# ScalarE issues the relative-bias transfers of layer 0's projection, and the expert loop's first rows are issued quarter by quarter

## The chip, the cores and the metric

The kernel runs on all 8 cores of one Trainium2 chip. Five cores (0 to 4) each own a share of the 256 latent tokens, three (5 to 7) a share of the 128 context tokens; all eight run the same instruction stream on different data, and no core waits for another. The metric is device time in microseconds (us) of the slowest core, as the median of several executions.

## The reference, cut to what matters

Two trunk layers over a context and over latents; each layer mixes tokens and then retrieves experts.

```
h = rms_norm(x, norm1) * (1 + sc1) + sh1
qa, ka, va, qb, kb, vb, gb, qc, kc, vc, mg = split_proj(h @ w_in_l)        # ONE projection, 8192 columns
oc = neighbourhood_attn(qc, kc, vc, c_nk, c_nv, nab_l)
#    s = q.k * scale + bias[h, row offset, column offset]   (learned relative bias, gathered per query and key)
x  = x + g1 * merge_out(mg, oa, ob, oc, wbr_l, wout_l)
h2 = rms_norm(x, norm2) * (1 + sc2) + sh2
# PEER, per token t and head: the best 16 of 128*128 experts by product keys
g  = softmax(top scores)
a  = gelu(einsum('thkd,td->thk', u_tab[ids], h2))
x  = x + g2 * einsum('thk,thkd->td', g * a, v_tab[ids])
```

In layer 0 the kernel computes the expert part densely: a gate matrix of 128 x 128 experts for each token (zero where the expert was not chosen), and then a loop over all 128 groups of 128 experts.

## The kernel before, in words

The program is a row of stages. Each stage is one block of code for each engine, and the block ends only when every engine has come to its end, SyncE (SP) with its issuing of DMAs included.

**The projection of layer 0** (`project`, from line 588 on) multiplies the normed tokens by 5120 columns of `w_in` in 20 units n = 0 to 19 of 512 columns by 512 input rows (1 MB each). Each unit lands in one of four buffers of `w_raw`; ScalarE (ACT) rounds it to `w_high` (`high_unit`, line 244), VectorE (DVE) takes the difference `w_low` (`low_unit`, line 254), and TensorE (PE) makes 24 matmuls of it, three for each product (lines 230 to 232). `w_high` and `w_low` have two buffers each, so ACT waits for PE's unit n-2 before unit n. SP issues unit n once DVE has split unit n-4, and behind each unit it puts on the same queue the rows of `w_mod` that this stage also sums (`late_rows`, 512 KB a step, one or two a unit; line 279). DVE adds these steps into `late_sums` between its units (line 296), in a fixed order: it waits for the row of a step before it goes on to the next unit.

GpSimd (POOL) opens its part of this stage with `expand_biases` (line 350): 16 DMAs from DRAM to DRAM (line 358), each writing 4 x 64 runs of 64 floats (256 bytes each, 64 KB in all) from the padded bias table into `bias_scratch`. Then POOL does the rotary turns (lines 627 to 640), once DVE has stored the columns they need. The attention stage behind the projection loads `bias_scratch` after all 16 have landed (line 765). The same function is called by SP in layer 0's attention for layer 1's table (line 778).

**The gate stage** (`spread_gates`, from line 2228 on) builds the gate matrices of two token tiles on PE, from rows that DVE, ACT and POOL make; ACT copies each finished pair out of PSUM (line 2342). Tile 0 lies in `gates_tile_0`, 128 x 128 x 128 floats. SP stores tile 0 to `gate_scratch` in DRAM in four quarters of 2 MB as soon as it is whole (line 2221). The expert loop's buffers (five rows of u, five of v, eight gate slots) lie in the same memory as `gates_tile_0`, so SP waits for all four stores and then issues the loop's first loads (`first_loads`: for each row e four DMAs of `peer_u`, line 2390, and one of `peer_v`, line 2395; then eight of `gate_scratch`, line 2381). After them it waits until tile 1 is whole and stores its first quarter (`gates_tile_first`). All of these are on SP's one queue.

**The expert loop** (`experts`, from line 2401 on) runs e = 0 to 127: DVE transposes a row of u (line 2508), ACT and DVE split it, PE scores it (into `ps_act`), ACT applies gelu (line 2476), DVE multiplies by the gates (line 2523), PE adds the product with v. Before the first gelu ACT waits until the stored quarter of tile 1 is in DRAM.

Of the kernel before, what the change touches and what calls it, by code (L numbers as in the profile page):

```python
# [346 lines left out]
FIRST_RING = 6  # L347


def expand_biases(eng, b, a, l):  # L350


    for r in range(LAT // GRID_W):
        for h in range(H):
            table = a["na_pad"][l, h, 7 - r:11 - r, :]
            src = bass.AP(tensor=table.tensor, offset=table.offset + 63, ap=[[127, 4], [-1, 64], [1, 64]])
            dst = b.bias[l][GRID_W * r:GRID_W * r + GRID_W, h * LAT:h * LAT + LAT]
            eng.dma_start(dst.rearrange("p (j n) -> j p n", j=4), src).then_inc(b.biases[l], 16)
# [220 lines left out]
def project(nc, b, a, l, landed, caches_in):  # L579
# [12 lines left out]
    with ExitStack() as ctx:  # L592
# [3 lines left out]
        with stage(nc, *[f"late_landed{j}" for j in range(RAW)], "late_used", "high", "split", "multiplied", "stored",  # L596
                   "swapped", "scaled", "rotated", also=landed) as (
                *late_landed, late_used, high, split, multiplied, stored, swapped, scaled, rotated), nc.Block() as block:
            scratch = b.turn_scratch

            @block.sync
            def _(sp):
                for n in range(RAW, 2 * N):
                    if n - RAW >= NORM_AHEAD:
                        sp.wait_ge(split, n - RAW + 1 - NORM_AHEAD)
                    project_load(b, a, l, landed, sp, n)
                    if n == N:
                        load_caches(b, a, l, sp, caches_in)
                    for step in late[n - RAW]:
                        load_modulation(sp, a, rows, steps, step, late_landed, late_used)  # L610

            @block.gpsimd
            def _(pool):
                if l == 0:
                    expand_biases(pool, b, a, l)
                done, place = 0, 0
                for jobs, chunks in zip(turns, (2, 4)):
                    pool.wait_ge(stored, chunks)
                    places = []
                    for t, c, n in jobs:  # L620
                        x = b.proj[:, t, c:c + n].rearrange("p (g a j d) -> p g a j d", a=2, j=2, d=16)
                        s = scratch[:, place:place + n].rearrange("p (g a j d) -> p g a j d", a=2, j=2, d=16)
                        places.append(place)
                        place += n
                        sin = b.cst[:, C_SIN + 64 * t:C_SIN + 64 * t + 64].rearrange("p (a j d) -> p a j d", a=2, j=2)
                        for j in range(2):
                            pool.tensor_tensor(s[:, :, :, j, :], x[:, :, :, 1 - j, :],
                                               sin[:, :, j, :].unsqueeze(1).to_broadcast([P, n // 64, 2, 16]),
                                               ALU.mult).then_inc(swapped, 1)
                    done += len(jobs)  # L630
                    pool.wait_ge(swapped, 2 * done)
                    for t, c, n in jobs:
                        x = b.proj[:, t, c:c + n].rearrange("p (g d) -> p g d", d=64)
                        cos = b.cst[:, C_COS + 64 * t:C_COS + 64 * t + 64]
                        pool.tensor_tensor(x, x, cos.unsqueeze(1).to_broadcast([P, n // 64, 64]),
                                           ALU.mult).then_inc(scaled, 1)
                    pool.wait_ge(scaled, done)
                    for (t, c, n), o in zip(jobs, places):
                        x = b.proj[:, t, c:c + n]
                        pool.tensor_tensor(x, x, scratch[:, o:o + n], ALU.add).then_inc(rotated, 1)  # L640
                pool.wait_ge(rotated, done)

            @block.scalar
            def _(act):
                for n in range(NORM_AHEAD, 2 * N):
                    high_unit(act, b, landed, multiplied, high, n)

            @block.vector
            def _(dve):
                def store(c):  # L650
                    t0, t1 = tiles[c]
                    dve.wait_ge(multiplied, 2 * c + 2)
                    dve.tensor_scalar(b.proj[:, t0:t1, c * 512:c * 512 + 512], acc[:, c % 2, 0:t1 - t0, :], 1.0, None,
                                      ALU.mult).then_inc(stored, 1)

                for n in range(NORM_AHEAD, 2 * N):
                    low_unit(dve, b, high, multiplied, split, n, ahead=NORM_AHEAD)
                    for step in late[n - 2] if 2 <= n < 2 + len(late) else ():
                        add_modulation(dve, b, rows, late_places(b), steps, step, late_landed, late_used)
                    if n >= 3 and n % 2:  # L660
                        store(n // 2 - 1)
                store(N - 1)

            @block.tensor
            def _(pe):
                for n in range(2 * N):
                    c, half = divmod(n, 2)
                    if half == 0 and c >= 2:
                        pe.wait_ge(stored, c - 1)
                    if n >= NORM_AHEAD:  # L670
                        pe.wait_ge(split, n + 1 - NORM_AHEAD)
                    for k4 in range(4):
                        k = 4 * half + k4
                        w = slice(k4 * 512, k4 * 512 + 512)
                        for i, t in enumerate(range(*tiles[c])):
                            r = slice(t * P, t * P + P)
                            last = product(pe, acc[:, c % 2, i, :], b.hhi[:, k, r], b.hlo[:, k, r],
                                           b.whi[:, n % b.spl, w], b.wlo[:, n % b.low_spl, w], k == 0, k == KD - 1)
                    last.then_inc(multiplied, 1)
# [1536 lines left out]
    return b.gm0[:, :, :].rearrange("p i n -> p (i n)")[:, start:start + FIRST_TILE_PARTS[i]]  # L2216


def store_gates(b, eng, t, q, rows, gates_out):

    eng.dma_start(b.gates[t].rearrange("i p n -> p i n")[:, 32 * q:32 * q + 32, :], rows).then_inc(gates_out[q], 16)
# [6 lines left out]
def spread_gates(nc, b, gates_out, first_loads):  # L2228
# [14 lines left out]
    with ExitStack() as ctx:  # L2243
# [9 lines left out]
        with stage(nc, "first_made", "first_made_act", "first_made_pool", "second_made", "measured", "summed", "stored",  # L2253
# [21 lines left out]
            def _(sp):  # L2275
# [3 lines left out]

                for q in range(4):  # L2280
                    sp.wait_ge(gates_out[q], 16)
                first_loads(sp)

                sp.wait_ge(stored, PAIRS)
                store_gates(b, sp, 1, 0, gm1_first[:, :, :], gates_out)
# [430 lines left out]
def program(nc, a):  # L2716
    RETIRED.clear()
    with ExitStack() as ctx:
# [30 lines left out]
        for l in range(DEPTH):  # L2749
# [3 lines left out]
            with sbuf(nc, "h_hi", [P, KD, len(tiles) * P], F32R) as b.hhi, \  # L2753
# [48 lines left out]
                with early(nc, 4) as gates_out, \  # L2802
# [2 lines left out]
                        early(nc, ROW_RING) as u_in, \  # L2805
                        early(nc, ROW_RING) as v_in, early(nc, GATE_RING) as g_in:

                    def first_loads(sp):
                        for e in range(ROW_RING):
                            load_u(b, a, l, sp, e, u_in)  # L2810
                            load_v(b, a, l, sp, e, v_in)
                        for e in range(GATE_RING):
                            load_gates(b, sp, e, g_in, 1)

                    spread_gates(nc, b, gates_out, first_loads)
                    experts(nc, b, a, l, gates_out, u_in, v_in, g_in)
# [39 lines left out]
```

## Time and profile before

| What | us |
|---|---|
| Median of 3 runs | 1988.25 |
| Their range | 1980.65 to 1992.01 |
| The profiled execution's own time | 1985.61 |
| Its span on the slowest core (core 5) | 1984.1 |
| Spans of the 8 cores | 1953.7 to 1984.1 |
| PE busy on core 5 | 1692.0 (85%) |
| DVE, ACT, POOL busy | 1367.1, 797.8, 343.0 |
| DMA moved | 392.74 MB, mean 198 GB/s |

The span is counted from the first to the last instruction of one core. A busy time is a sum over stages, and each stage has a limit of its own; so the table says little about an edit within one stage, and the rows below are taken from the two stages that are edited: the projection of layer 0 runs from about 55 to 193 us of core 5's span, and the stretch from the gate stores to the first gelu of the expert loop from 633 to 698 us.

### The profile page before, as it was taken

What the parts mean: (1) busy time and instruction counts of PE and PEld (TensorE: products, weight loads), DVE (VectorE), ACT (ScalarE), POOL (GpSimd) and SP (SyncE); (2) the same over time, 40 slices, a digit from 0 to 9 for tenths busy, and PEclk for the clock granted to TensorE, in tenths of its full rate; (3) what the DMA queues carried; (4) which work ended last, traced back from release to release, by engine and by line L of the source; (5) the groups of instructions that cost most, each with busy time, mean ns of one, the idle gap of its engine ahead of it and who ended that gap; (6) DMA issues with size and microseconds to landing.
All of it is one profiled execution on the core that took longest, in us unless ns stands there. A gap on an engine that the chain in (4) does not pass through costs nothing. (4 is left out here: it accounts for less than half of the span.)

```text
span 1984.1 us, 24862 instructions; the slowest of 8 cores (1953.7 to 1984.1 us)
## 1 busy us (share of the span) xinstructions
PE 1692.0 (85%) x8893; PEld 1368.2 (69%) x8893; DVE 1367.1 (69%) x2319; ACT 797.8 (40%) x1203; POOL 343.0 (17%) x298
## 2 busy tenths in 40 slices
PE   2699868987888599999999999999979669646897
PEld 2577656777647589999999999999767556432332
DVE  5485765765989677777878787878455557694444
ACT  1222634324128455455454454454243456420001
POOL 0370020004238200000000000000032110144552
PEclk7888768998899799999999999999889869877999
DMA  9893355874342999999999999998175149517996
GB/s 267 198 266 110 93 182 157 266 210 94 103 150 62 254 244 259 242 237 235 239 236 213 232 219 231 227 226 200 42 226 180 49 154 306 191 40 247 313 305 212
DMA packets 264411, 392.74 MB, mean 198 GB/s; under 512 B 23937, under 2 KB 173729, under 8 KB 264161
## 3 DMA queue, kind: packets, MB, share of 16 engines
q1 hardware_dynamic: 215249, 319.27, 62.3%
q0 software_dynamic: 16400, 56.16, 9.0%
q10 hardware_dynamic: 32640, 15.74, 4.4%
q8 instruction: 71, 1.16, 0.3%
q14 instruction: 51, 0.42, 0.1%
HBM read 371.43 MB, written 21.71 MB: 198 GB/s over the span
## 5 line engine op out<-in xcount | busy, mean ns | idle before, releaser
L230 PE MATMUL ps_act<-h_hi,u_hi 128*128 128x256 f32 x1024 | 292.2, 285 | 21.3 <-DVE u_lo L2513 21.3
L231 PE MATMUL ps_act<-h_lo,u_hi 128*128 128x256 f32 x1024 | 292.2, 285 | 0.0
L232 PE MATMUL ps_act<-h_hi,u_lo 128*128 128x256 f32 x1024 | 292.1, 285 | 0.0
L244 ACT ACTIVATE w_high<-w_raw 128x2048 fp32r<-128x2048 f32 x93 | 178.6, 1922 | 253.3 <-PE proj_acc L232 112.0
L254 DVE TENSOR_TENSOR w_low<-w_raw,w_high 128x2048 fp32r<-128x2048 f32 x86 | 205.0, 2388 | 88.6 <-ACT w_high L244 55.8
L254 POOL TENSOR_TENSOR w_low<-w_raw,w_high 128x2048 fp32r<-128x2048 f32 x7 | 33.7, 4816 | 1145.1 <-ACT w_high L244 1145.0
L230 PEld LDWEIGHTS ps_act<-h_hi,u_hi 128*128 128x128 f32 x1024 | 198.8, 194 | 26.7 <-DVE u_lo L2513 21.9
L2532 DVE TENSOR_TENSOR v_lo<-gates_tile,v_hi 128x1024 fp32r<-128x1024 f32 x128 | 156.9, 1225 | 73.0 <-ACT v_hi L2493 72.5
L231 PEld LDWEIGHTS ps_act<-h_lo,u_hi 128*128 128x128 f32 x1024 | 198.8, 194 | 4.8
L230 PE MATMUL expert_acc<-v_hi,w_hi 128*128 128x512 f32 x512 | 200.9, 392 | 0.2 <-DVE v_lo L2532 0.2
L231 PE MATMUL expert_acc<-v_lo,w_hi 128*128 128x512 f32 x512 | 200.7, 392 | 0.0
L232 PE MATMUL expert_acc<-v_hi,w_lo 128*128 128x512 f32 x512 | 199.2, 389 | 0.0
L232 PEld LDWEIGHTS ps_act<-h_hi,u_lo 128*128 128x128 f32 x1024 | 198.7, 194 | 0.0
L2508 DVE STREAM_TRANSPOSE gates_tile<-gates_tile 128x1024 f32<-128x1024 f32 x128 | 158.3, 1238 | 14.8 <-PEq L2256 14.8
L2513 DVE TENSOR_TENSOR u_lo<-gates_tile,u_hi 128x1024 fp32r<-128x1024 f32 x128 | 156.4, 1223 | 1.3 <-ACT u_hi L2470 1.0
L230 PE MATMUL proj_acc<-w_high,h_hi 128*128 128x512 f32 x296 | 123.4, 417 | 36.0 <-PEq L430 20.6
L2470 ACT ACTIVATE u_hi<-gates_tile 128x1024 fp32r<-128x1024 f32 x128 | 134.9, 1054 | 12.8 <-DVE gates_tile L2508 12.7
L2493 ACT ACTIVATE v_hi<-gates_tile 128x1024 fp32r<-128x1024 f32 x128 | 135.7, 1060 | 2.6 <-issue 0.6
L2640 DVE CUSTOM_DVE_ANT_0 products<-w_raw,ps_token 128x1024 f32<-128x1024 f32 x52 | 63.5, 1222 | 100.6 <-PE ps_token L2662 64.2
L2485 ACT ACTIVATE w_hi<-gates_tile 128x256 fp32r<-128x256 f32 x128 | 53.6, 419 | 194.6 <-PE expert_acc L232 179.8
L232 PE MATMUL proj_acc<-w_high,h_lo 128*128 128x512 f32 x296 | 122.4, 414 | 0.0
L231 PE MATMUL proj_acc<-w_low,h_hi 128*128 128x512 f32 x296 | 122.0, 412 | 0.0
(384 smaller groups left out, 3401.3 us busy)
## 6 DMA issues: line engine op xcount, KB each, us to landing
w_raw<-w_in_in SPq DMA_DIRECT2D x64, 1024.0 KB, 9.7
gates_tile<-peer_u_in SPq DMA_DIRECT2D x512, 128.0 KB, 7.9
gates_tile<-peer_v_in SPq DMA_DIRECT2D x128, 512.0 KB, 9.9
w_raw<-w_mod_in SPq DMA_DIRECT2D x32, 512.0 KB, 5.4
gates_tile<-gate_scratch ACTq DMA_DIRECT2D x120, 128.0 KB, 9.1
w_raw<-w_branch_in SPq DMA_DIRECT2D x12, 1024.0 KB, 6.8
proj<-w_mod_in SPq DMA_DIRECT2D x16, 512.0 KB, 8.1
late_rows<-w_mod_in SPq DMA_DIRECT2D x16, 512.0 KB, 10.9
```

The lines of the kernel that those rows point to most:

```text
L230: pe.matmul(out, ah, bh, start=first, stop=False, skip_group_check=True)
L231: pe.matmul(out, ah, bl, start=False, stop=False, skip_group_check=True)
L232: return pe.matmul(out, al, bh, start=False, stop=last, skip_group_check=True)
L244: act.activation(b.whi[:, n % b.spl, :], b.wraw[:, raw, :], ACT.Copy).then_inc(high, 1)
L254: dve.tensor_tensor(b.wlo[:, n % b.low_spl, :], b.wraw[:, (n + first) % RAW, :], b.whi[:, n % b.spl, :].bitcast(F32), ALU.subtract).then_i ...
L2470: act.activation(uhi[:, e % 2, :], u_t[:, e % 2, :], ACT.Copy).then_inc(u_high, 1)
L2485: act.activation(whi[:, e % 2, :], wt[:, e % 2, :], ACT.Copy).then_inc(w_high, 1)
L2493: act.activation(vhi[:, e % 2, :], v[:, e % ROW_RING, :], ACT.Copy).then_inc(v_high, 1)
L2508: dve.transpose(u_t[:, e % 2, :].rearrange("p (k m c) -> p m k c", m=4, c=32), u[:, e % ROW_RING, :].rearrange("p (m k c) -> p m k c", m=4 ...
L2513: dve.tensor_tensor(ulo[:, e % 2, :], u_t[:, e % 2, :], uhi[:, e % 2, :].bitcast(F32), ALU.subtract)\
L2532: dve.tensor_tensor(vlo[:, e % 2, :], v[:, e % ROW_RING, :], vhi[:, e % 2, :].bitcast(F32), ALU.subtract).then_inc(v_low, 1)
L2640: dve.tensor_tensor_reduce(prod[:, :], b.u_ring[slot], xb[:, q % 2].rearrange("p c n -> p (c n)"), 1.0, 0.0, ALU.mult, ALU.add, accum_out= ...
```

## The change

Two edits. First, `expand_biases` takes the numbers of the transfers that are wanted, POOL no longer calls it in the projection, and ACT issues one of layer 0's 16 transfers behind each of its units 1 to 16. Second, `first_loads` is called inside the loop of the four waits, with the quarter whose store has just been waited for, and issues those rows whose memory ends in that quarter; the gate slots go with quarter 2.

```diff
+BIASES = H * LAT // GRID_W
+
+def expand_biases(eng, b, a, l, wanted=range(BIASES)):
     for r in range(LAT // GRID_W):
         for h in range(H):
+            if r * H + h not in wanted:
+                continue
...
             @block.gpsimd
             def _(pool):
-                if l == 0:
-                    expand_biases(pool, b, a, l)
...
                 for n in range(NORM_AHEAD, 2 * N):
                     high_unit(act, b, landed, multiplied, high, n)
+                    if l == 0 and n <= BIASES:
+                        expand_biases(act, b, a, l, [n - 1])
...
+def quarter_rows(i, q):
+    quarter = P * NK // 4
+    ends = [sum(FIRST_TILE_PARTS[:i]) + (e + 1) * D for e in range(ROW_RING)]
+    return [e for e, end in enumerate(ends) if (end - 1) // quarter == q]
...
                 for q in range(4):
                     sp.wait_ge(gates_out[q], 16)
-                first_loads(sp)
+                    first_loads(sp, q)
...
-                    def first_loads(sp):
-                        for e in range(ROW_RING):
+                    def first_loads(sp, q):
+                        for e in quarter_rows(0, q):
                             load_u(b, a, l, sp, e, u_in)
+                        for e in quarter_rows(1, q):
                             load_v(b, a, l, sp, e, v_in)
-                        for e in range(GATE_RING):
-                            load_gates(b, sp, e, g_in, 1)
+                        if q == 2:
+                            for e in range(GATE_RING):
+                                load_gates(b, sp, e, g_in, 1)
```

On ScalarE, in the projection of layer 0, the program before has nothing but the roundings (`w_high`, one a unit; 19 of them in this block):

```order
L643 UNCONDITIONAL_BRANCH
L244 ACTIVATE w_high<-w_raw 128x2048 x19
L598 UNCONDITIONAL_BRANCH
```

Now a bias transfer stands behind each of the first 16:

```order
L646 UNCONDITIONAL_BRANCH
L244 ACTIVATE w_high<-w_raw 128x2048
L363 DMA bias_scratch<-na_pad_in 4x64x64
L244 ACTIVATE w_high<-w_raw 128x2048
L363 DMA bias_scratch<-na_pad_in 4x64x64
L244 ACTIVATE w_high<-w_raw 128x2048
L363 DMA bias_scratch<-na_pad_in 4x64x64
```

The pattern goes on until 16 transfers are issued; on POOL the row with `x16` that opened its block is gone.

On SP, in the gate stage, the rows between the four stores of tile 0 and the first store of tile 1 were, before, a row of u and a row of v in turn:

```order
L2221 DMA gate_scratch<-gates_tile_5029 128x32x128 x4
L2390 DMA gates_tile_5029<-peer_u_in 32x4x256 x4
L2395 DMA gates_tile_5029<-peer_v_in 128x1024
L2390 DMA gates_tile_5029<-peer_u_in 32x4x256 x4
L2395 DMA gates_tile_5029<-peer_v_in 128x1024
```

and now they are:

```order
L2233 DMA gate_scratch<-gates_tile_5029 128x32x128 x4
L2402 DMA gates_tile_5029<-peer_u_in 32x4x256 x20
L2407 DMA gates_tile_5029<-peer_v_in 128x1024 x5
L2393 DMA gates_tile_5029<-gate_scratch 128x128 x8
L2233 DMA gate_scratch<-gates_tile_first 128x32x128
```

The same 33 loads stand there, u ahead of v. Quarter 0 releases rows 0 to 3 of u, quarter 1 row 4 of u and rows 0 to 2 of v, quarter 2 rows 3 and 4 of v and the eight gate slots, quarter 3 nothing.

## Rows read from the trace of the kernel before

**Rows 1.** Spans of the cores, from first to last instruction.
```profile
core 5: 1984.1 us, clock 0.908
core 7: 1975.6 us, clock 0.927
```
**Rows 2.** Waits 50 to 104 us, core 5: engine, line, releaser; total, times, longest.
```profile
ACT w_high L244 <- PE proj_acc L232: 23.6, 4, 10.6
DVE late_sums L296 <- DMA late_rows<-w_mod_in: 15.1, 2, 14.5
ACT w_high L244 <- DMA w_raw<-w_in_in: 13.7, 2, 9.1
```
**Rows 3.** Waits 50 to 104 us, core 0.
```profile
PE proj_acc L230 <- DVE w_low L254: 10.6, 1, 10.6
```
**Rows 4.** Timeline of SP's queue, projection: start, duration, what is issued.
```profile
72.75 10.62 SPq L279 DMA_DIRECT2D late_rows<-w_mod_in  x1
83.42 1.43 SPq L565 DMA_DIRECT2D w_raw<-w_in_in  x1
```
**Rows 5.** Timeline of DVE and PE, projection; in brackets idle time before and releaser.
```profile
92.41 1.28 DVE L296 SCALAR_TENSOR_TENSOR late_sums<-late_rows,condition,late_sums 128x1024 f32<-128x1024 f32 x1 [14.47 <-DMA late_rows<-w_mod_in]
...
95.95 0.80 PE L230 MATMUL proj_acc<-w_high,h_hi 128*128 128x512 f32 x1 [11.51 <-DVE w_low L254]
```
**Rows 6.** DMA queues, 55 to 93 us: packets, MB, share of 16 engines.
```profile
q1 hardware_dynamic: 3158, 7.14, 65.3%
q0 software_dynamic: 1202, 1.03, 25.9%
```
**Rows 7.** Windows, core 5: busy times, granted clock, DMA share, GB/s.
```profile
33.00:47.00 14.00, 3.57 (x16) 3.49 (x16) 9.64 (x14) 1.24 (x1) 0.00 (x0) 0.50 1.02 310
...
105.00:165.00 60.00, 58.85 (x225) 48.27 (x224) 48.76 (x25) 17.88 (x10) 30.62 (x14) 0.82 0.90 259
```
**Rows 8.** The same window on core 0.
```profile
105.00:165.00 60.00, 56.91 (x237) 45.51 (x236) 49.52 (x27) 19.21 (x10) 27.38 (x12) 0.97 0.92 267
```
**Rows 9.** Timeline of POOL, projection.
```profile
55.39 13.22 POOL L358 DMA_DIRECT2D bias_scratch<-na_pad_in  x15 [3.13 <-POOLq L430]
91.28 0.86 POOL L358 DMA_DIRECT2D bias_scratch<-na_pad_in  x1 [22.67 <-issue]
```
**Rows 10.** Layer 1's bias transfers from SP: ns min/median/max, first and last start.
```profile
L358 SPq DMA_DIRECT2D bias_scratch<-na_pad_in x16: 676/886/5437, 205.8 to 225.3; - x16
```
**Rows 11.** DMA queues, 215 to 230 us, columns as in rows 6.
```profile
q1 hardware_dynamic: 3388, 0.85, 26.3%
```
**Rows 12.** Timeline of SP's queue, gate stage; the x of a row are merged.
```profile
633.36 21.22 SPq L2221 DMA_DIRECT2D gate_scratch<-gates_tile  x4
664.40 1.77 SPq L2390 DMA_DIRECT2D gates_tile<-peer_u_in  x4
...
677.29 5.88 SPq L2381 DMA_DIRECT2D gates_tile<-gate_scratch  x8
683.22 0.76 SPq L2221 DMA_DIRECT2D gate_scratch<-gates_tile_first  x1
```
**Rows 13.** Timeline of ACT and DVE, end of gate stage and start of expert loop.
```profile
671.92 1.06 ACT L2352 ACTIVATE gates_tile<-gates_tile_first 128x1024 f32<-128x1024 f32 x1
...
684.38 2.37 DVE L2508 STREAM_TRANSPOSE gates_tile<-gates_tile 128x1024 f32<-128x1024 f32 x2 [14.83 <-PEq L2256]
...
697.95 0.39 ACT L2476 ACTIVATE gates_tile<-ps_act 128x256 f32<-128x256 f32 x1 [3.06 <-DMA gate_scratch<-gates_tile_first]
```
**Rows 14.** Windows of the same stretch, core 5, columns as in rows 7.
```profile
660.00:665.00 5.00, 4.60 (x38) 4.27 (x38) 4.79 (x11) 3.15 (x7) 0.00 (x0) 1.00 0.69 210
665.00:670.00 5.00, 3.89 (x31) 3.45 (x30) 4.55 (x14) 2.17 (x4) 0.00 (x0) 1.00 0.60 175
670.00:684.00 14.00, 0.76 (x7) 0.57 (x6) 0.00 (x0) 2.15 (x3) 0.00 (x0) 0.62 1.06 246
...
720.00:760.00 40.00, 40.00 (x260) 36.56 (x259) 30.32 (x36) 20.36 (x29) 0.00 (x0) 1.00 1.08 260
```

More of the change, by code:

```diff
@@ L347 @@
 FIRST_RING = 6
-def expand_biases(eng, b, a, l):
+BIASES = H * LAT // GRID_W
+def expand_biases(eng, b, a, l, wanted=range(BIASES)):
     for r in range(LAT // GRID_W):
         for h in range(H):
+            if r * H + h not in wanted:
+                continue
             table = a["na_pad"][l, h, 7 - r:11 - r, :]
```

## The prediction

> **What bounds the kernel now.** I read the spans of the cores first: core 5 sets the time, 8.5 us behind core 7 (1984.1 against 1975.6) [rows 1]. So the sum is made on core 5, and core 0 is looked at as a second case. The table of busy times is of little help, because both edits lie within single stages; I went to the waits and the timelines of these two.
>
> In the projection PE works without a gap until it stops for 11.51 us, released at 95.95 by DVE's `w_low` [rows 5]. DVE was not slow: it stood 14.47 us in front of a `late_rows` transfer that came at 92.41, and in the same stretch ACT waited 13.7 us for weights [rows 2, 5]. SP's own queue took 10.62 us to accept one such row at 72.75, and the next weights went out at 83.42 only [rows 4]. Core 0 has the same hole, 10.6 us [rows 3]. So for some 12 us this stage waits for DMA. What the DMA engines do in those 38 us: 25.9% of their time goes to the software queue, which carries nothing but POOL's bias transfers (1.03 MB), and 65.3% to SP's queue, 7.14 MB [rows 6]. That is 0.259 x 38 = 9.8 us of all 16 engines for the biases. Without them SP's queue moved 310 GB/s [rows 7]. Later the stage is bound by PE: 58.85 of 60 us busy on core 5 from 105 to 165, with the clock granted at 0.82 there, between the two levels of 1.2 and 2.4 GHz, and the DMA share at 0.90 [rows 7]; core 0 stands at clock 0.97 and DMA share 0.92 [rows 8].
>
> At the second place, tile 1 is whole at about 672 (ACT's copy of it starts at 671.92), and yet the loop's first DVE instruction starts at 684.38 [rows 13], because the block ends only when SP has issued its last store at 683.22 + 0.76 = 683.98 [rows 12]. But the barrier is not the last wait: the first gelu at 697.95 is released by the landing of tile 1's first quarter [rows 13], which stands on SP's queue behind all first loads. From 720 on PE is busy 40.00 of 40 us [rows 14]. So what counts is when that store lands, and that is a matter of how long the DMA engines were idle before it.
>
> **The first edit, part by part.** It removes POOL's 16 issues. POOL itself gains nothing that counts: 15 are issued within 13.22 us, and the last is done at 92.1 [rows 9], before the rotary turns may begin. It adds 16 issues to ACT. The nearest rows are SP's issues of the same shape, median 886 ns, longest 5437 [rows 10]. Each stands behind a rounding, where ACT next waits for PE, 23.6 us in four waits, or 5.9 a time [rows 2]; 0.9 us is hidden there. The dear case of 5.4 us would just fit as well. I take 0, with bounds of 0 and 16 x 0.9 = 14 us if that cover were gone.
>
> What moves is DMA work. Taken away between 55 and 93: 9.8 us of every DMA engine. Given back: a price per transfer that the projection does not show for a hardware queue, so I take layer 1's, which lie alone on SP's queue from 215 to 230: 3388 packets of 256 bytes, 13.2 transfers' worth of 256, took 26.3% of 16 engines over 15 us, that is 3.95 us of sixteen or 15.8 us of four [rows 11]. This is the share of about four engines and not of sixteen, so one transfer holds four engines 15.8 / 13.2 = 1.2 us and the others not at all. ACT's units 1 to 4 come by 76 and unit 5 at about 82, so 4.5 transfers stand ahead of the row that DVE waits for: 4.5 x 1.2 = 5.4 us on the four engines, and a row is in only when the slowest of its engines is done. Gain in the hole: 9.8 - 5.4 = 4.4 us. Its bounds: 0 if the row comes no earlier, and 11.5 if the hole closes. What speaks for more is that SP's queue moved 7.14 MB in 38 us, where 310 GB/s would have made it 23 us [rows 6, 7]. With the hole shorter, what is late next is PE itself.
>
> The Trainium skill (DMA: Bandwidth & Descriptors, "Why a DMA increments its semaphore by 16 and not by 1") says that a DMA from SP or ACT is spread over the largest number of engines up to 16 that divides the slowest dimension on both sides, and always over the lowest-numbered ones. For a shape of 4 x 64 x 64 that is four engines, the same four each time; the trace agrees as far as the share of 26.3% goes. With all sixteen instead, the 5.4 us above would be 1.3 and the gain 8.5.
>
> The other 11.5 transfers now fall between 82 and 165. They add 11 x 1.2 = 13 us to four engines in 60 to 75 us, at a share of 0.90 already [rows 7]: 1.08 to 1.12. Shares of 1.06 and 1.08 are held for 14 and 40 us elsewhere [rows 14], and SP's weights run up to four units ahead of PE, so on core 5, with its slow units, I take 0 for it; bounds 0 and 9 us (below). On core 0 the units are shorter and the same work would cost it most of its gain, but core 0 is far from being the slowest.
>
> **The second edit.** SP is done with issuing the four stores at 633.36 + 21.22 = 654.6, and waits until 664.40 for the last to land [rows 12]. By then quarters 0 and 1 are long in DRAM (four in 30 us make 7.5 us each). Now 23 of the loads are issued from 654.6 on, behind the stores on the same queue, and the DMA engines find work the moment the stores end. Before, they ran at shares of 0.69 and 0.60 from 660 to 670, against 1.06 after it [rows 14]. Lost: 0.37 x 5 + 0.46 x 5 = 4.15 us of share, or 4.15 / 1.06 = 3.9 us. The store of tile 1's quarter must wait for tile 1 (672) and for 18.8 us of issuing (683.22 - 664.40), now from 654.6: 673.4. At that time the engines still have loads queued, since 5.5 MB at 246 GB/s [rows 14] from 662.5 last until 685, so the queue never runs dry and the store lands 3.9 us earlier, at 694. The barrier itself falls at about 674 instead of 684, but that 10 us is swallowed by the wait for this store. u ahead of v costs nothing: both are in by 685, before the first gelu. Bounds: 0 if the issues are held up behind the stores until 664, and 6 if the start of the loop also profits from loads that are queued earlier.
>
> **Sum.** 4.4 + 3.9 = 8.3 us. The profiled execution took 1985.61 (1.5 around its span of 1984.1), 2.6 below the median of 1988.25. By its own time: 1985.6 - 8.3 = 1977.3; put against the median, 1988.25 - 8.3 = 1980.
>
> **Rivals.**
> (a) The hole closes wholly. For it: the 310 GB/s above. Against: the transfers on four engines. 11.5 + 3.9 = 15.4, so 1973.
> (b) The bias work only changes its place. In favour: DMA share 0.90 and 0.92 in the rest of the stage, so each byte taken from 55 to 93 is paid later; against: PE had no wait there on core 5. Only the second edit pays: 1984. The Trainium skill (same page, "Issuing engines are not separate DMA queues") holds that starting DMAs from several engines saves only the time of the sequencer, which is this rival; rows 6 show the same sixteen engines shared by both queues.
> (c) The store of tile 1 comes no earlier, because SP's issues stall behind 8 MB of stores (the four stores took 21.22 us to issue for that reason [rows 12]). Then only the first edit pays: 1984.
> (d) Slower: the same four engines become the bound of the projection. They get 16 x 1.2 = 19 us where every engine had 9.8. It decides once their share, 0.90 + 13/60 = 1.12, is more than they can hold; then each weight unit is late by its transfer. Price: at least 19 - 9.8 = 9 us, and all 19 if nothing is won in the hole, less the 3.9 of the second edit: 1993 to 2003. What speaks against it is PE's slow pace on core 5; on cores 0 and 6 it is closer.
>
> **How the numbers follow.** The forecast 0.45, (a) 0.15, (b) 0.15, (c) 0.12, (d) 0.13. 0.5% is 9.9 us, about what a measurement of this kernel can tell from no change: faster is below 1978.3, slower above 1998.2. Faster: all of (a) and 0.18 of the forecast's 0.45 (its sum is 1.6 us short of the line and its bounds are wide), 0.33. Slower: 0.08 of (d). Same: 0.59. The range reaches from 1970, within (a), to 1994, the near end of (d).
>
> **What would show it.** Right: PE's hole around 84 to 96 shrinks to about 7 us on core 5, no q0 in 55 to 93, the ACT queue's share near a quarter of the engines while it works, ACT's waits for PE shorter but its units unmoved against PE, the first gelu 3 to 5 us nearer to ACT's last copy of tile 1, DMA share above 0.9 from 660 to 670. Wrong: new waits of ACT for `w_raw` or of DVE for `late_rows` after 105, issues on ACT of several us, or a gelu that is as far from the last copy of tile 1 as before (26 us). A core other than 5 that becomes the slowest by its granted clock would hide all of it.

## The result and the profile after

The changed kernel takes 0.9941 of the time before, with a 95% interval of 0.9914 to 0.9968 (19 executions of each; those with one die slowed are left out of the ratio, though not of the medians, 1987.39 and 1988.89 us). That is 11.7 us less, with bounds of 6.4 and 17.1. A second comparison of the same two kernels, `after_again` below, gave 0.9961 (0.9935 to 0.9987), 7.8 us less. The forecast was 8.3 us less.

A single execution's span says little here. In the profiled one core 6 is the slowest, with 1981.8 us, while core 5, which set the time before, took 1971.3:

```profile
core 5: 1971.3 us, clock 0.912
core 6: 1981.8 us, clock 0.917
```

So two stretches are read on all eight cores instead. **P** runs from the start of PE's first matmul of the projection to that of its first in the attention stage. **G** runs from the start of ACT's copy of tile 1's first rows (line 2352 before, 2364 after), its last work in the gate stage, to the first gelu of the expert loop. P and G are read from the timelines of one execution of each kernel. The single cores of one execution scatter by 2 to 5 us in P (standard deviation), so a mean over eight cores is good to about 1.2 us. The means are:

| us | P | G |
|---|---|---|
| before | 136.0 | 25.9 |
| after | 132.4 | 21.6 |
| gain | 3.6 | 4.3 |

The sum, 7.9 us, is within both intervals. The stretches between and behind moved by up to 4.5 us either way from execution to execution, with the granted clock, and show no step with the edits.

**The projection.** These are the waits of core 5 from 50 to 125 us (engine, line, releaser; total, times, longest), to be held against [rows 2], and then the two places where PE stands still:

```profile
ACT w_high L244 <- PE proj_acc L232: 44.7, 10, 9.5
DVE late_sums L296 <- DMA late_rows<-w_mod_in: 12.3, 3, 6.5
PE proj_acc L230 <- DVE w_low L254: 9.3, 2, 5.3
...
110.99 0.50 PE L230 MATMUL proj_acc<-w_high,h_hi 128*128 128x512 f32 x1 [4.00 <-DVE w_low L254]
123.64 0.76 PE L230 MATMUL proj_acc<-w_high,h_hi 128*128 128x512 f32 x1 [5.27 <-DVE w_low L254]
...
106.19 2.54 DVE L296 SCALAR_TENSOR_TENSOR late_sums<-late_rows,condition,late_sums 128x1024 f32<-128x1024 f32 x1 [5.23 <-DMA late_rows<-w_mod_in]
117.49 2.67 DVE L296 SCALAR_TENSOR_TENSOR late_sums<-late_rows,condition,late_sums 128x1024 f32<-128x1024 f32 x2 [6.55 <-DMA late_rows<-w_mod_in]
```

The hole of 11.51 us that ended at 95.95 [rows 5] is gone. In its place stand two, 4.00 and 5.27 us, some 15 and 28 us later. They are released in the same way, by DVE that stood in front of a `late_rows` transfer. ACT's wait for weights is no longer in the list. The DMA queues of core 5 from 55 to 93 us (packets, MB, share of 16 engines), as in [rows 6]:

```profile
q1 hardware_dynamic: 4008, 9.14, 82.3%
q10 hardware_dynamic: 1370, 0.35, 4.7%
```

SP's queue moves 9.14 MB where it moved 7.14. The software queue is gone, and ACT's, q10, takes 4.7% where it took 25.9%. PE is busy all of this window, and then less than before (busy times of PE, PEld, DVE, ACT and POOL, granted clock, DMA share, GB/s), as in [rows 7]. The first line is of the kernel before, the other two of the changed one:

```profile
55.00:93.00 38.00, 29.45 (x120) 23.67 (x120) 12.76 (x8) 11.26 (x6) 14.07 (x16) 0.90 0.91 216
...
55.00:93.00 38.00, 38.00 (x156) 30.88 (x156) 22.91 (x14) 13.02 (x7) 6.72 (x4) 0.93 0.87 250
...
105.00:165.00 60.00, 50.73 (x187) 41.03 (x186) 37.13 (x23) 15.32 (x8) 15.23 (x10) 0.82 0.85 246
```

PE gains 38.00 - 29.45 = 8.6 us of work in the first window and falls back from 58.85 to 50.73 in the later one.

**The start of the expert loop.** SP's queue, ACT and DVE on core 5, as in [rows 12, 13]:

```profile
651.91 17.06 SPq L2402 DMA_DIRECT2D gates_tile<-peer_u_in  x20
669.01 2.32 SPq L2407 DMA_DIRECT2D gates_tile<-peer_v_in  x5
671.37 5.73 SPq L2393 DMA_DIRECT2D gates_tile<-gate_scratch  x8
677.22 0.58 SPq L2233 DMA_DIRECT2D gate_scratch<-gates_tile_first  x1
...
669.66 1.06 ACT L2364 ACTIVATE gates_tile<-gates_tile_first 128x1024 f32<-128x1024 f32 x1
...
690.22 0.38 ACT L2488 ACTIVATE gates_tile<-ps_act 128x256 f32<-128x256 f32 x1 [2.47 <-DMA gate_scratch<-gates_tile_first]
...
678.21 2.37 DVE L2520 STREAM_TRANSPOSE gates_tile<-gates_tile 128x1024 f32<-128x1024 f32 x2 [10.91 <-PEq L2268]
```

The loads now go out while the stores are still running. The gelu comes 690.22 - 669.66 = 20.6 us after the copy; before it was 697.95 - 671.92 = 26.0. The row of 17.06 us hides one long issue. These are the same 20 transfers one by one (ns min, median, max; first and last start):

```profile
L2402 SPq DMA_DIRECT2D gates_tile<-peer_u_in x20: 428/429/7203, 651.9 to 668.5; - x20
```

The first of them, issued behind the four stores, is held for 7.20 us. On the other cores it is 7.1 to 7.2 us, and 6.6 to 7.2 in `after_again`. Most of the rest take 0.43 us, as before. Its data are there at once when the stores end: on core 5 the last store lands at 662.79 and the first row at 662.92, where 2.95 us lay between them before. The store that ends the block is issued 7.6 us behind the copy and not 1.5, and the loop's first DVE instruction comes 8.5 us after it, where 2 were expected.

### The profile page after: what moved, and what is told of

The parts are those of the page before. It is cut to its first block and busy times, and to the rows that moved or that the text cites. A ratio compares the mean times of both kernels' runs of the same rounds, so it can differ in the third digit from the quotient of the medians.

```text
span 1981.8 us, 24861 instructions; the slowest of 8 cores (1950.8 to 1981.8 us)
## 1 busy us (share of the span) xinstructions
PE 1701.4 (86%) x8893; PEld 1371.2 (69%) x8893; DVE 1356.0 (68%) x2319; ACT 795.1 (40%) x1203; POOL 325.8 (16%) x282
```

## The experiments

Each is the changed kernel with one more edit, except where its diff says otherwise. P and G are means over the eight cores of one profiled execution.

### One edit at a time

`only_bias` has the first edit and not the second:

```diff
                 for q in range(4):
                     sp.wait_ge(gates_out[q], 16)
-                    first_loads(sp, q)
+                first_loads(sp)      # u and v of each row in turn, then the gate slots
```

> The first edit alone: ScalarE issues layer 0's 16 bias transfers, the expert loop's first loads are issued as in the kernel before. Two stretches are read on all 8 cores and averaged: P, from PE's first matmul of the projection to its first of the attention stage (136.0 us in the kernel before, 132.4 after), and G, from ACT's last copy of tile 1 to the first gelu (25.9 before, 21.6 after). If the edits are independent and each acts where the prediction put it: P 132.4 +- 1, G 25.9 +- 1, whole time about 3.6 us (0.2%) less than before. If the first edit only gives DMA work another place (rival b) and the 3.6 us of P are chance: P 136. If it does more than its stage shows: ratio below 0.995.

P 130.4, G 25.9. It has too few timed executions for a ratio.

`only_rows` has the second and not the first:

```diff
             def _(pool):
+                if l == 0:
+                    expand_biases(pool, b, a, l)
...
-                    if l == 0 and n <= BIASES:
-                        expand_biases(act, b, a, l, [n - 1])
```

> The second edit alone: the bias transfers stay on GpSimd, the first loads are issued by quarter. Independent edits: P 136.0 +- 1.5, G 21.6 +- 1, time about 4.3 us (0.2%) less. Rival (c), issues stalled behind the stores: G 25.9. If tile 1's store gets through earlier for another reason, as a calmer HBM, G would lie between.

P 133.7, G 21.5; ratio 0.9954 (0.9921 to 0.9987). G follows the second edit alone, to 0.1 us. P follows the first, with a scatter that these pairs show: 136.0 and 133.7 with the software queue, 130.4, 132.4 and 132.3 (`after_again`) with ACT's. The means are 134.9 and 131.7, a gain of 3.2 us. By the scatter of the single cores (16 against 24) that is 3.2 +- 2.3 us, so there is a gain, but its size is not well known. The edits don't touch each other.

### No bias transfers

```diff
-                    if l == 0 and n <= BIASES:
-                        expand_biases(act, b, a, l, [n - 1])
...
-                    sp.wait_ge(b.biases[l], 16 * 4 * H)
                     sp.dma_start(bias[:, :, :, :].rearrange("p t h n -> p t (h n)"),
-                                 b.bias[l].rearrange("(t p) n -> p t n", p=P)).then_inc(bias_in, 16)
+                                 a["x"].rearrange("(t p) n -> p t n", p=P)).then_inc(bias_in, 16)
```

> Layer 0's 16 bias transfers are left out altogether, and the attention stage loads an input of the same size in place of the expanded table; all else as in the changed kernel. This is the floor for the first edit. If the bias work given back later costs the changed kernel what its two new holes show (about 4 us at 98 to 108 and 6 at 114 to 123), P falls by up to 10 us below 132.4. If those holes come from the weights, late rows and caches alone, P stays at 131 to 132.4. By my own sum (11.5 transfers of 1.2 us on four engines, costing core 5 nothing) P 131.5 to 132.4.

P 122.8, G 21.6. The kernel leaves out the biases, so it cannot be used. Its time is the floor, and it lies 9 us under the changed kernel. So the transfers cost 134.9 - 122.8 = 12 us from POOL and still 131.7 - 122.8 = 9 us from ACT. My own "131.5 to 132.4" was wrong. Its ratio, 0.9941 (0.9920 to 0.9962), shows less than its stretches do: 13.3 + 4.3 = 17.6 us would make 0.991. I don't know why. This run and the three around it (`only_bias`, `only_rows`, `double`) were timed on one chip, the seven further down on another, each against the kernel before on the same chip.

On core 5, DVE's wait for `late_rows` from 50 to 190 us and a hole of PE, of this kernel:

```profile
DVE late_sums L296 <- DMA late_rows<-w_mod_in: 9.1, 4, 4.9
...
108.34 0.50 PE L230 MATMUL proj_acc<-w_high,h_hi 128*128 128x512 f32 x1 [4.00 <-DVE w_low L254]
```

and of the changed one:

```profile
DVE late_sums L296 <- DMA late_rows<-w_mod_in: 13.2, 4, 6.5
```

That hole is like the first of the changed kernel's two, 4.00 us long, in a kernel without any bias transfer. So the new holes are not all bias work. From 100 to 150 us PE stands still, in stops of more than 0.9 us, for 3.4 us before and 4.2 in `only_rows`, for 8.0 to 8.7 us with the first edit and for 5.1 us here, as means over the cores.

Over the eight cores DVE's wait for `late_rows` is 22.0 us before and 23.3 in `only_rows`; 18.2, 21.8 and 19.5 in the changed kernel, `after_again` and `only_bias`; and 11.0 without transfers. So most of what the transfers cost shows up as this wait. The gain from the change of queue does not show in it clearly.

P can also be split into the time in which PE is idle and that in which it is busy (means over the cores):

| us | P | PE idle | PE busy | granted clock over P |
|---|---|---|---|---|
| before | 136.0 | 15.3 | 120.8 | 0.913 |
| `only_rows` | 133.7 | 16.1 | 117.6 | 0.939 |
| after | 132.4 | 12.2 | 120.2 | 0.915 |
| `after_again` | 132.3 | 14.1 | 118.2 | 0.945 |
| `only_bias` | 130.4 | 13.0 | 117.3 | 0.957 |
| `no_bias` | 122.8 | 7.6 | 115.1 | 0.973 |

Of the first edit's 3.2 us, 2.6 are idle time. Of the 9 us that are left down to the floor, 5.5 are idle time; the other 3.5 are the same matmuls run through in less time at a higher granted clock. Whether the transfers hold the clock down, or it was higher in that execution for another reason, is not shown.

### Twice the load on ACT's queue

```diff
                         expand_biases(act, b, a, l, [n - 1])
+                        expand_biases(act, b, a, l + 1, [n - 1])
...
-                if l + 1 < DEPTH:
-                    expand_biases(sp, b, a, l + 1)
```

> ScalarE issues layer 1's 16 bias transfers too, one beside each of layer 0's, and SyncE no longer issues them in the attention stage: twice the load on the hardware queue in the projection, all else as in the changed kernel. If the four engines that carry these transfers bound the projection (rival d), P rises by up to 16 x 1.2 = 19 us, and by at least 6. If only bytes count, 1 MB more at about 290 GB/s adds at most 3.6 us. If the stage has room for them, P stays at 132.4 +- 1. In the attention stage 20 us of SP's issuing go, from which I expect nothing or a gain of 1 or 2 us.

P 148.9, 16.5 us more; ratio 1.0039 (1.0017 to 1.0061). That looked like rival (d), four engines as the bound. But DVE's wait for `late_rows` is only 5.8 us over the cores, and the trace names another releaser. ACT's issues on core 5 (ns min, median, max; first and last start), and whom ACT waits for from 50 to 210 us:

```profile
L363 ACTq DMA_DIRECT2D bias_scratch<-na_pad_in x32: 596/1761/14388, 53.5 to 175.3; - x32
...
ACT w_high L244 <- issue: 55.1, 8, 13.6
```

An issue that takes 14.4 us keeps ACT from its rounding. Over the cores the issues add up to 96.1 us, and ACT's waits put down to them add up to 54.4 us. So the stage waits for ACT here, and ACT for its issues.

### Sixteen engines in place of four

```diff
-            src = bass.AP(..., offset=table.offset + 63, ap=[[127, 4], [-1, 64], [1, 64]])
+            src = bass.AP(..., offset=table.offset, ap=[[1, 64], [127, 4], [1, 64]])      # layer 0 only
...
-            eng.dma_start(dst.rearrange("p (j n) -> j p n", j=4), src)
+            eng.dma_start(dst.rearrange("p (j n) -> p j n", j=4), src)
```

> As the changed kernel, but each of layer 0's bias transfers is written with the 64 rows as its slowest dimension (64 x 4 x 64 in place of 4 x 64 x 64), still 64 KB in runs of 256 bytes, one behind each of ScalarE's units 1 to 16. Rows of the table are read in rising instead of falling order. So far P, the mean over the cores from PE's first matmul of the projection to its first of the attention stage, is 136.0 in the kernel before, 132.4 and 130.4 with the first edit, 122.8 without any bias transfer and 148.9 with twice as many. If the cost sits on four engines that hold 16 x 1.2 = 19 us more than the others: spread over sixteen it is 4.8 us each, and P falls to 122.8 + 4 = about 125 to 127. If it is the small runs themselves, or the second queue, whatever the engines: P stays at 131 +- 1.5.

The `...` stands for `tensor=table.tensor`; the old lines stay for layer 1. This kernel leaves out the reversal of the 64 rows, so its biases are not the right ones; the bytes moved are the same.

P 131.5; ratio 0.9983 (0.9952 to 1.0014). The issues are free now:

```profile
L364 ACTq DMA_DIRECT2D bias_scratch<-na_pad_in x16: 559/560/692, 52.1 to 153.1; - x16
```

They take 9.1 us in all on each core, where the changed kernel has 27.3 and, once more, 36.2. That they block with the old shape and not with this one fits what the Trainium skill says (DMA: Bandwidth & Descriptors, "Why a DMA increments its semaphore by 16 and not by 1"): a slowest dimension of 4 uses four engines, one of 64 sixteen. The edit also turns the direction in which the rows are read, and no run separates the two. But P stays, so four engines were not what cost the 9 us, and neither were ACT's held issues, which are gone here. DVE's wait for `late_rows`, 22.4 us over the cores, is as long as it was. The time of the DMA engines is much the same too: 6.1 us of sixteen here, 5.1 in the changed kernel (3.9% of 38 us and 5.0% of 72 over the cores). The price of a transfer was well sized, 5.1 us of sixteen engines are 20.4 of four, or 1.3 for each of 16 transfers, where 1.2 was taken; what it would do to the stage was not.

### The same queue, all of it early

```diff
-                    if l == 0 and n <= BIASES:
-                        expand_biases(act, b, a, l, [n - 1])
+                    if l == 0 and n <= 4:
+                        expand_biases(act, b, a, l, range(4 * n - 4, 4 * n))
```

> As the changed kernel, but ScalarE issues four bias transfers behind each of its units 1 to 4, so that all 16 are out by about 76 us, as they nearly were from GpSimd. This keeps the early time and changes the queue. If the four engines' load is what counts, wherever it falls before the last weight load: P 131 +- 2 with the hole back at about 80 to 90. If the early time is what made the kernel before slow: P 136. If both: P above 138, since 19 us on four engines then stand ahead of the late row where 9.8 us on all did.

P 138.6; ratio 1.0010 (0.9979 to 1.0042). The waits of core 5 for issues and DMA, 50 to 190 us:

```profile
ACT w_high L244 <- issue: 27.2, 3, 13.7
DVE late_sums L296 <- DMA late_rows<-w_mod_in: 7.8, 3, 3.5
```

Early and on the hardware queue is worse than early and on the software queue (134.9), although it takes less DMA time: 5.2 us of sixteen engines from 55 to 165 over the cores, against 10.7. The holes before 100 us are back, but with another cause: behind DVE stands ACT, whose waits put down to its issues are 28.9 us over the cores. POOL had nothing to do while its last issue was held up (22.67 us, [rows 9]); ACT has a rounding to make every 5.5 us.

### The same queue, all of it late

```diff
+                    if l == 0 and 15 <= n < 19:
+                        expand_biases(act, b, a, l, range(4 * (n - 15), 4 * (n - 15) + 4))
```

> As the changed kernel, but ScalarE issues four bias transfers behind each of its units 15 to 18, from about 145 us on, when few weight loads are left. If the stage is held up only while weight loads are still to come: P 122.8 to 125, as without bias transfers, 7 to 9 us less than the changed kernel, and the whole kernel 0.6% under the one before times what the second edit gives, a ratio of about 0.990. The price, if any, is in the attention stage, whose load of the expanded table waits for all 16: about 19 us after the first, so by 175 to 185, before it is issued. If that load comes late, P is low and the stage behind longer by as much.

P 135.4; ratio 0.9987 (0.9954 to 1.0021). A miss of more than 10 us. ACT's timeline on core 5:

```profile
144.90 1.92 ACT L244 ACTIVATE w_high<-w_raw 128x2048 fp32r<-128x2048 f32 x1 [3.57 <-PE proj_acc L232]
144.93 14.47 ACTq L363 DMA_DIRECT2D bias_scratch<-na_pad_in  x4
159.84 1.91 ACT L244 ACTIVATE w_high<-w_raw 128x2048 fp32r<-128x2048 f32 x1 [13.01 <-issue]
```

Four issues hold ACT for 14.47 us, and PE then has one hole of 8.42 us here, of 5.5 to 12 on the cores. The DVE waits of the middle of the stage have mostly gone (8.0 us over the cores for `late_rows`), so the late place may be right and the engine wrong.

### The late place, issued by an engine with nothing to do

```diff
                     for step in late[n - RAW]:
                         load_modulation(sp, a, rows, steps, step, late_landed, late_used)
+                if l == 0:
+                    expand_biases(sp, b, a, l)
...
-                    if l == 0 and n <= BIASES:
-                        expand_biases(act, b, a, l, [n - 1])
```

> As the changed kernel, but layer 0's 16 bias transfers are issued by SyncE, behind its last weight load and late row (about 160 us), instead of by ScalarE. ScalarE issued them late in late_act too, and stood still for 14 us behind blocked issues, with a hole of some 10 us in PE; SyncE has nothing to do after its last load. If that blocking is what spoiled the late place, and DMA work ahead of weights and late rows is what costs P: P 122.8 +- 1.5, as with no bias transfers. If the transfers hurt the stage wherever they are: P 131. The price may be in the attention stage: they take about 20 us of issuing, until about 175 to 182, where PE ends the projection at about 180; a load of the expanded table that comes too late would show as a wait of DVE for na_bias of several us (1.8 in the kernel before). Time: 9 us less than the changed kernel, a ratio of 0.990 to 0.993.

P 125.1, G 21.0; ratio 0.9911 (0.9875 to 0.9946), while `after_again`, beside it on the same chip, has 0.9961. SP's queue, and then DVE's wait for the expanded table, on core 5:

```profile
148.68 24.05 SPq L363 DMA_DIRECT2D bias_scratch<-na_pad_in  x16
...
DVE na_bias L893 <- DMA na_bias<-bias_scratch: 0.5, 1, 0.5
```

The same 16 transfers in the same shape keep SP at issuing for 24 us, one of them for 6.8, and nobody waits for SP. P is 7 us under the changed kernel and 2.3 over the floor, just outside the range that was expected. Of the 7 us, 4.0 are idle time of PE (9.1 against 13.1) and 2.7 busy time, at a granted clock of 0.968. With `late_act` this settles the first edit: what the bias work costs depends on what stands behind it, in the instruction stream of the engine that issues it and on the DMA engines.

### The store of tile 1 ahead of a third of the loads

`both_new` is `late_act` with

```diff
                 sp.wait_ge(stored, PAIRS)
                 store_gates(b, sp, 1, 0, gm1_first[:, :, :], gates_out)
+                first_loads(sp, None)     # u row 4 and v rows 2 to 4, left out above
```

> As late_act, and in the gate stage the first quarter of tile 1 is stored after rows 0 to 3 of u, 0 and 1 of v and the gate slots (3.5 MB of loads), with u row 4 and v rows 2 to 4 (2 MB) behind it. G, the mean from ScalarE's last copy of tile 1 to the first gelu, is 25.9 before and 21.6 after. If the first gelu waits for nothing but the bytes ahead of this store on the queue: 2 MB less at about 250 GB/s is 8 us, so G 14 to 15. If the loop then starves for the loads that now stand behind the store, PE gets gaps in its first eight experts and most of the gain is given back: the time to the tenth expert's first matmul tells it. If the DMA engines, not the queue's order, decide: G 21.

G 24.4; ratio 0.9988 (0.9971 to 1.0006). None of the three cases that were expected: G grew by 2.8 us although the store has 2 MB less ahead of it. SP's queue on core 5:

```profile
664.81 0.37 SPq L2233 DMA_DIRECT2D gate_scratch<-gates_tile_first  x1
665.23 8.49 SPq L2403 DMA_DIRECT2D gates_tile<-peer_u_in  x4
673.76 1.37 SPq L2408 DMA_DIRECT2D gates_tile<-peer_v_in  x3
676.81 9.54 SPq L2403 DMA_DIRECT2D gates_tile<-peer_u_in  x16
```

The block ends when SP has issued the three v rows of the third line, at 675.13; the fourth line is the loop's own work. Here the first transfer behind the store of tile 1 is held, for 6.79 of the 8.49 us. From ACT's copy to the loop's first DVE instruction it is 14.5 us over the cores, and 10.0 more to the gelu, which no core spends waiting for the store. So there are two chains to the gelu. In the kernel before they were nearly level: 13.2 us to the end of the block and 12.7 from there, of which the wait for the store was only 0.8 to 3.7 us. In the changed kernel it is 9.7 and 11.9.

### Both places mended

`best` is `sp_late` with the store ahead of the same loads, which now stand at the head of the loop's own block:

```diff
             def _(sp):      # experts
+                load_u(b, a, l, sp, 4, u_in)
+                for e in range(2, ROW_RING):
+                    load_v(b, a, l, sp, e, v_in)
                 for e in range(ROW_RING, ROW_RING + 3):
                     next_u(e)
```

> As sp_late, and the first quarter of tile 1 is stored ahead of u row 4 and v rows 2 to 4, which SyncE now issues in the loop's own block, so that the gate stage's block does not wait for them. In both_new SyncE was still issuing them for 10 us behind the store, the block ended at 683, and G was 24.4 against 21.6. If G is set by the later of two, the block's end plus some 10 us to the first gelu, and the landing of the store: G 18 to 19. If only the landing counts: G 14. If the rows that stand behind the store are missed by the loop: G below 20 but PE holes after it. Ratio to the kernel before 0.988 to 0.992.

P 123.7, G 14.4; ratio 0.9908 (0.9877 to 0.9938). G is 6.6 us under `sp_late`'s and well under the 18 to 19 that were expected first. It is 3.8 us to the end of the block and 10.6 behind it; no core waits more than 0.9 us for the store, so the two chains are nearly level again. The total does not show the gain. The loop gives it back, as the third case had it: from the first gelu to the last it takes 723.8 us over the cores, against 715.8 in `sp_late` and 715.7 in the changed kernel. DVE and the window from 760 to 820 us on core 5:

```profile
770.13 1.25 DVE L2523 STREAM_TRANSPOSE gates_tile<-gates_tile 128x1024 f32<-128x1024 f32 x1 [6.59 <-DMA gates_tile<-peer_u_in]
791.41 0.76 DVE L294 TENSOR_SCALAR gates_tile_later<-gates_tile_later,condition 128x1024 f32<-128x1024 f32 x1 [8.27 <-DMA gates_tile_later<-w_mod_in]
...
760.00:820.00 60.00, 52.88 (x306) 47.69 (x306) 40.52 (x49) 24.94 (x36) 0.00 (x0) 0.91 1.08 258
```

The same window of the changed kernel:

```profile
760.00:820.00 60.00, 60.00 (x384) 54.60 (x383) 46.41 (x56) 29.78 (x44) 0.00 (x0) 1.00 1.06 257
```

The DMA engines are full in both, at 258 and 257 GB/s. PE started 7 us earlier and ran into its supply: the rows of u and the modulation rows arrive when they always did. So the wait moved from before the first gelu into the loop. `best` and `sp_late` cannot be told apart by time; either beats both kernels.

### The changed kernel once more

> The changed kernel once more, beside the others on the same chip. It gives the spread of the two stretches between executions: P 132.4 +- 1.5 and G 21.6 +- 0.5. The comparison with sp_late and best is made against it. Ratio 0.994 as measured, or nearer to 0.997 to 0.998 by the sum of the stretches (3.6 + 4.3 = 7.9 us).

P 132.3, G 21.4; ratio 0.9961 (0.9935 to 0.9987). The edit is none; the two stretches repeat to 0.2 us in the mean, for P closer than its scatter makes likely, as P of a single core ranged from 125.4 to 140.2.

## Why the prediction came out as it did

The size and the sign were right, 8.3 us forecast and 7.9 by the two stretches. Several of the steps behind them were not, and for the first edit two errors cancelled, which is luck.

1. **POOL's transfers make the hole.** Held. Without them on POOL's queue PE has no gap of more than 0.7 us before 95 on any of the eight cores (`only_bias`, after). With them, in `only_rows`, it stands at 5 to 16 us.
2. **ACT's issues cost nothing, 0.9 us each.** Held only in part. On core 5 they take 0.61 us, with 1.71 at most. But over the cores they add up to 27 and 36 us in two executions of the same kernel, because single issues are held; ACT's waits for them were 1.8 and 8.6 us. What an issue is held for the trace does not say. It is not the load of the DMA engines alone, as `sixteen` has no held issue at the same P. The bound that I drew, 5.4 us which "would just fit", was one issue; `late_act` shows four in a row at 14.5 us. The term itself was rightly put at 0 for this kernel: without the held issues P is 131.5, with them 131.7.
3. **The hole shrinks by 4.4 us, to about 7.** Failed at this place: it closed wholly, as rival (a) had it. SP's queue moved 2 MB more in the window, and the 5.4 us for transfers on four engines, taken off the gain, did not appear there.
4. **The other 11.5 transfers cost core 5 nothing.** Failed, the other way. Two new holes of 4.00 and 5.27 us begin at 107 and 118. The check on this was done on the engines' share, 1.08 to 1.12, and on weights that run ahead of PE. But what arrives late are `late_rows`, and DVE's fixed order makes PE wait for them. That is rival (b)'s mechanism, part of the work paid for later. `no_bias` prices it: 9 us of bias cost are left after the edit, of 12 before. Errors 3 and 4 cancel: 11.5 won, 9.3 in new holes on core 5, part of which `no_bias` has too. P of core 5 fell from 139.7 to 134.9, which is 2.6 us more than the holes make: 1.2 are shorter stops elsewhere, and 1.4 are busy time (125.4 to 124.0 us), with the granted clock over P at 0.83 before and 0.87 after. That the forecast 4.4 us came out near the measured 3.2 to 3.6 is luck. The Trainium skill's rule on issuing engines (same page, "Issuing engines are not separate DMA queues"), set beside rival (b), agrees with `sixteen` and `no_bias`: the transfers still take the time of the same engines from the weights. What the change of engine saved is, as I read it, the cheaper transfer, 5.1 us of sixteen engines for 10.7 on the software queue. That is argued and not shown: place and queue changed together, and the run that has the cheap transfers in the early place (`early_act`) is slower, for ACT's sake.
5. **Four engines (rival (d)).** Fell. Spread over sixteen, P is the same. What costs so much in `double` is the blocked issue.
6. **The second edit gains 3.9 us.** Held: 4.3. But that the barrier's 10 us "is swallowed by the wait for this store" was wrong in both halves. The block's end moved by only 3.5 us against the copy (13.2 to 9.7), since the first load behind the stores was held for 7.2 us, which rival (c) had as its reason (the sum had 18.8 us of issuing, from 654.6 to 673.4; on core 5 it took 25.9, from 651.9 to 677.8); and it was worth something, as the chain behind it was within 0.8 to 3.7 us of deciding already.

Of the signs named beforehand, the missing q0 and the nearer gelu came as written. So did the DMA share from 660 to 670 (0.78 and 0.91 over the cores before, 0.96 and 1.02 after), but it was a poor sign: `only_bias` has 0.95 and 1.08 there without the second edit, as its stores end some 6 us earlier. The hole of 7 us did not come, nor did a quarter of the engines for ACT's queue: its share while its packets were under way was 0.10. Two things listed as what would show the prediction wrong did appear, and show where it was: new waits of DVE for `late_rows` after 105, and issues on ACT of several us, 5.0 to 10.4 at the longest on every core but core 5.

## What to carry to other kernels

Before a transfer is moved to another engine's instruction stream, ask what that engine does while the issue is blocked: the late place was worth 7 us from an idle engine and cost 3 to 4 from a busy one. In a stage that is near its DMA supply, moved bytes are paid for at the next load that someone waits for, and this may be a small side load on the same queue, not the large one that was watched. And a start made earlier is worth only what the supply behind it can follow: measure to the end of the loop, not to its first instruction.

## What the runs showed of the hardware

- A bias issue of 4 x 64 x 64 that was not held took ScalarE 0.61 us and SyncE 0.87 in the median (`sp_late`); the longest took ScalarE 14.4 us (`double`). The same 64 KB written as 64 x 4 x 64 took 0.56 us and never more than 0.69, on any core (`sixteen`).
- The first load that SyncE issued behind four running stores of 2 MB was held for 6.6 to 7.2 us in both profiled executions of the changed kernel, and most of the loads behind it took 0.43 us each.
- The same bytes in the same runs cost 10.7 us of all sixteen DMA engines from the software queue (27.7% of 38 us and 0.3% of 72, over the cores) and 5.1 us from a hardware queue. In the same early place ACT's queue took 5.2 us (`early_act`), so it is not the place; what in the software queue makes the difference was not separated.
- In the changed kernel PE's granted clock on core 5 was 1.00 from 93 to 105 us and 0.82 from 105 to 165, with more idle time in the later window than before at the same 0.82. Less work for PE did not bring the clock back there.
